# Output stages: tiles 0 to 4 regrouped by DMA and turned by VectorE, tiles 5 to 7 by TensorE

### What is the reference?

```python
def first_block(x, positions, e_g_in, e_w_in, ..., g_final):
    for layer in range(DEPTH):          # DEPTH = 2
        j = layer // 2
        if layer % 2 == 0:
            x = mla_swa_layer(x, positions, ...)    # x + (o * silu(gate)) @ w_out   (output stage 1)
        else:
            x = fox_layer(x, ...)                   # x + (o * silu(gate)) @ w_out   (output stage 2)
    return rms_norm(x, g_final)
...
def hybrid_mixer(x, w_in, ...):
    z = x @ w_in
    ...
    return mixed @ w_out                            # output stage 3
...
def memory_cross_attention(x, mem, w_q, w_kv, w_o):
    ...
    return o @ w_o                                  # output stage 4
...
def grouped_moe(x, router_w, ...):
    scores = jax.nn.sigmoid((xt @ router_w).astype(jnp.float32))
...
```

### What does the change do?

The normed tiles 0 to 4 of each stage are read back from memory, where they have been stored, into the columns of tiles 6 and 7 of `HT`, by eight DMAs of 64 KB each: partition 32q + t of the staging area holds the 128 channels of piece j, q of the tokens t, 32 + t, 64 + t and 96 + t. VectorE then turns a tile by two instructions on all 128 partitions. Tile 2p - 2 is turned behind the fourth product's add of pair p, tile 2p - 1 ahead of the second product's add of pair p + 1. Tiles 5 to 7 stay with TensorE. Stage 1 now stores its normed tiles 0 to 4 as well. The channels stand in another order in `HT` (`grouped`), so the rows of four weights are put in the same order on the host, and TensorE's transposes read every fourth column of `XN`.

```diff
                 if ready is not None:
                     P.wait_ge(*ready[half])
                 for j in range(4):
-                    k = 4 * half + j
-                    m = tr(view[:, 128 * j:128 * j + 128], src[:, 128 * k:128 * k + 128])
+                    m = tr(view[:, 128 * j:128 * j + 128], src[:, half, j])
                 m.then_inc(n.sem, 1)
 
         def rope(dst, src, tmp, t, heads):
...
                 self.sq = sq_done.block(NT) if sq else None
                 self.scaled = None if sq else sq_done.again(NT)
                 self.half = None if sq else xn_half.block(1)
-                self.by_pe = (1, 3, 5, 6, 7) if sq else tuple(range(NT))
+                self.by_pe = (5, 6, 7)
+                self.grouped = rows_grouped.block(128 * 5)
                 self.turn, self.a, self.v = x_turned.block(2 * len(self.by_pe)), ht_a.block(len(self.by_pe)), ht_v.block(NT)
                 self.proj, self.res = proj_done.block(made), res_done.block(NT)
                 self.first, n = made // 2, 4 - made // 2
...
                 m = mm(st.bank(p, i), left[:, k, :], right[:, k, :], k == 0, k == 3)
             m.then_inc(st.made.sem, 1)
 
+        def grouped(a):
+
+            return a.rearrange("p (j f k) -> p j k f", j=2, k=4)
+
         def pe_pair_turn(st, t):
             P.wait_ge(ht_a, st.a_n(t))
-            P.wait_ge(ht_v, st.v + max([i + 1 for i in st.by_pe if i < t], default=0))
+            P.wait_ge(ht_v, st.v + t)
             whole = (xn_done, st.xn + t + 1)
             halves = st.half is not None and t == NT - 1
-            turn_tile(XN[t % 2], x_turned, ready=((xn_half, st.half + 1) if halves else whole, whole))
+            turn_tile(grouped(XN[t % 2]), x_turned, ready=((xn_half, st.half + 1) if halves else whole, whole))
 
         def pe_out_pairs(st, names, before, more=None, ahead=None, late={}, begun=0, behind=None, turned=None):
 
...
                         late[p, j]()
                     if p > st.first or i >= begun:
                         pe_pair(st, p, j)
-                    if p and i == 1 and 2 * p - 2 in st.by_pe:
-                        pe_pair_turn(st, 2 * p - 2)
                     if p and i == 3:
+                        if 2 * p - 1 in st.by_pe:
+                            pe_pair_turn(st, 2 * p - 1)
+                    if p > 1 and i == 2:
+                        pe_more(2 * p - 3)
+                    if p and i == 5:
                         pe_more(2 * p - 2)
-                        pe_pair_turn(st, 2 * p - 1)
-                    if p and i == 5:
-                        pe_more(2 * p - 1)
+                        if p == 3:
+                            pe_more(5)
             if turned is not None:
                 turned()
             pe_pair_turn(st, 6)
...
                 V.wait_ge(st.passed, 5 * n + 5)
                 vec.tensor_tensor(b[:, 0:512], b[:, 0:512], zb, ADD).then_inc(res_done.sem, 1)
 
-        def dve_tile_turn(st, t, quarters):
+        def sp_regroup(st, t, stored, src, per=16):
+
+            if t >= NT - 3:
+                return
+            Y.wait_ge(d_sn[t % 2], stored[t % 2] + per * (t // 2 + 1))
+            if t >= 2:
+                Y.wait_ge(ht_v, st.v + t - 1)
+            at = 128 * (NT - 2 + t % 2)
+            rows = src[128 * t:128 * t + 128, :].rearrange("(a t) (j q e) -> q j t a e", a=4, q=4, j=2)
+            for q in range(4):
+                to = HT[32 * q:32 * q + 32, :, at:at + 128].rearrange("p (a j) e -> p j a e", j=2)
+                for j in range(2):
+                    sync.dma_start(to[:, j], rows[q, j]).then_inc(rows_grouped.sem, 16)
+
+        def dve_tile_turn(st, t):
 
             if t < 0:
                 return
-            V.wait_ge(xn_done, st.xn + t + 1)
-            for a in quarters:
-                for q in range(4):
-                    at = 128 * t + 32 * a
-                    m = vec.transpose(HT[32 * q:32 * q + 32, :, at:at + 32],
-                                      XN[t % 2][32 * a:32 * a + 32, :].rearrange("p (k q c) -> p k q c", q=4, c=32)[:, :, q, :])
-                if a == 3:
-                    m.then_inc(ht_v.sem, 1)
+            V.wait_ge(rows_grouped, st.grouped + 128 * (t + 1))
+            at = 128 * (NT - 2 + t % 2)
+            for j in range(2):
+                m = vec.transpose(HT[:, 4 * j:4 * j + 4, 128 * t:128 * t + 128].rearrange("p k (a t) -> p a k t", t=32),
+                                  HT[:, :, at:at + 128].rearrange("p (a j) (f k) -> p j a k f", j=2, k=4)[:, j])
+            m.then_inc(ht_v.sem, 1)
 
         def dve_pairs_rms(st, names, before, xb, gains, made=0):
             meet(V, before)
...
                 dve_out_sum(st, t, xb)
                 dve_out_norm(st, t, gains)
             for p in range(st.first, 4):
-                dve_tile_turn(st, 2 * p - 2, (0,))
+                dve_tile_turn(st, 2 * p - 3)
                 dve_pair(st, p, 1)
-                dve_tile_turn(st, 2 * p - 2, (1,))
                 dve_pair(st, p, 2)
-                dve_tile_turn(st, 2 * p - 2, (2, 3))
                 dve_pair(st, p, 3)
-                if p:
-                    dve_turned(st, 2 * p - 1)
+                dve_tile_turn(st, 2 * p - 2)
+                if p == 3:
+                    dve_turned(st, 5)
                 dve_pair(st, p, 4)
                 dve_out_norm(st, 2 * p, gains)
                 dve_pair(st, p, 5)
...
         g_out1 = d_g.block(16)
         x_out1 = x_block()
         s_out1 = [d.block(16 * n) for d, n in zip(d_sx, (3, 3, 2))]
+        s_rows1 = [d.block(16 * n) for d, n in zip(d_sn, (3, 2))]
         out1_over = over(res_done, xn_done, ht_a, ht_v, x_turned) + out1.over
 
         def sp_out1():
...
             for t in range(NT):
                 Y.wait_ge(res_done, out1.res + t + 1)
                 sync.dma_start(x1[128 * t:128 * t + 128, :], XB[t % 3]).then_inc(d_sx[t % 3].sem, 16)
+                if t < NT - 3:
+                    Y.wait_ge(xn_done, out1.xn + t + 1)
+                    sync.dma_start(x2[128 * t:128 * t + 128, :], XN[t % 2]).then_inc(d_sn[t % 2].sem, 16)
                 if t + 3 < NT:
-                    Y.wait_ge(xn_done, out1.xn + t + 1)
                     Y.wait_ge(d_sx[t % 3], s_out1[t % 3] + 16 * (t // 3 + 1))
                     load_tile(x[0], t + 3, out1)
+                sp_regroup(out1, t, s_rows1, x2)
 
         def stored_all(eng):
             for d, n in x1_stored:
...
                     sync.dma_start(d[128 * t:128 * t + 128, :], XN[t % 2]).then_inc(d_sn[t % 2].sem, 16)
                 if t + 3 < NT:
                     load_tile(src, t + 3, st)
+                sp_regroup(st, t, stored, dst[0], 16 * len(dst))
 
         def dve_layer_norm(st, t, gains, stored, per):
             s, buf, xn = lnst[t % 3], XB[t % 3], XN[t % 2]
             V.wait_ge(d_g, gains)
-            V.wait_ge(x_turned, st.turn + 2 * t - 2)
+            if t >= 2 and t - 2 in st.by_pe:
+                V.wait_ge(x_turned, st.turn_n(t - 2) + 2)
             if t >= 2:
                 V.wait_ge(d_sn[t % 2], stored[t % 2] + per * (t // 2))
             vs(vec.scalar_tensor_tensor(xn, buf, s[:, 12:13], GN_L, SUB, MUL))
...
                 landed(V, name)
             dve_pair_right(st)
             for p in range(4):
+                dve_tile_turn(st, 2 * p - 3)
                 dve_pair(st, p, 1)
                 dve_pair(st, p, 2)
-                if p:
-                    dve_turned(st, 2 * p - 2)
                 dve_pair(st, p, 3)
-                if p:
-                    dve_turned(st, 2 * p - 1)
+                dve_tile_turn(st, 2 * p - 2)
+                if p == 3:
+                    dve_turned(st, 5)
                 dve_pair(st, p, 4)
                 V.wait_ge(res_done, st.res + 2 * p + 1)
                 dve_layer_stats(lnst[2 * p % 3], XB[2 * p % 3])
...
             a = inputs[name].reshape(8, 128).T
         elif name == "mem_2":
             a = inputs[name][0].T
+        elif name in ("o_w_in", "w_in_2", "w_xq_2", "router_w_2"):
+            w = inputs[name]
+            a = w.reshape(-1, 128, 4, w.shape[-1]).swapaxes(1, 2).reshape(w.shape)
         elif name == "w_gate_up_2":
             a = _np.concatenate([inputs["w_gate_2"], inputs["w_up_2"]], axis=3)
         else:
```

More of the change, by code:

```diff
@@ L378, in act_tables, with natural @@
             act.activation(cosT[:, :, 16:32], tiled(kk, 8), ACT.Sin).then_inc(sin_done.sem, 1)
+        def natural(a):
+            return a.rearrange("p (j k f) -> p j k f", j=2, f=128)
         def turn_tile(src, n, b4=4, b5=5, ready=None):
@@ L1221, in act_out_squares @@
                 C.wait_ge(x_turned, st.turn_n(i - 2) + 2)
-            elif i >= 2:
-                C.wait_ge(ht_v, st.v + i - 1)
-            if stored is not None and i >= 2:
+            if i >= 2 and (i - 2 not in st.by_pe or st is not out1):
                 C.wait_ge(d_sn[i % 2], stored[i % 2] + 16 * (i // 2))
@@ L1244, in program @@
```

(33 more changed lines are left out.)

### What does the profiler show before the change?

How to read it: one execution, slowest core, us unless ns; L and a number is a source line. 1 busy time by engine, 2 the same in 40 slices (tenths; PEclk the granted TensorE clock), 3 DMA queues, 4 the chain that set the end, 5 groups by cost and what they waited for, 6 DMA issues and landing times.

```text
span 2344.6 us, 25543 instructions
## 1 busy us (share of the span) xinstructions
PE 2250.1 (96%) x9297; PEld 1287.0 (55%) x9297; DVE 1438.3 (61%) x2951; ACT 583.6 (25%) x1339; POOL 730.2 (31%) x565
## 2 busy tenths in 40 slices
PE   8899999999999999999999999999999999969995
PEld 4677656764444444444444566774465464448784
DVE  4544424556667888877868546667541144678877
ACT  2344433331223223323231211112110031100105
POOL 1000000016555565565456000001752105522225
PEclk9999999999999999999999999999999999979998
DMA  7000210032011011011025410110343022378986
GB/s 243 1 1 1 90 37 1 1 110 81 36 36 36 19 36 36 19 36 36 18 91 171 113 36 14 45 36 33 138 156 140 0 72 75 126 266 265 309 256 267
DMA packets 134972, 204.34 MB, mean 87 GB/s; under 512 B 17480, under 2 KB 75720, under 8 KB 134840
## 3 DMA queue, kind: packets, MB, share of 16 engines
q1 hardware_dynamic: 127208, 183.61, 23.2%
q0 software_dynamic: 6768, 18.80, 3.1%
q10 hardware_dynamic: 864, 0.22, 0.0%
HBM read 172.26 MB, written 36.19 MB: 89 GB/s over the span
## 4 chain that ended last, share of the span: by engine, by line
PE 68%; DVE 13%; POOL 8%; issue 7%; ACT 2%; DMA 2%; SPq 0%; POOLq 0%; DVEq 0%; ACTq 0%
PE banks L172 64%; PE banks L175 4%; POOL arena L2209 3%; DVE arena L3904 2%; DVE arena L2106 2%; DVE arena L2058 1%; DMA arena<-x_scratch 1%; DVE arena L2074 1%; POOL arena L1488 1%; DVE arena L2114 1%; POOL arena L1489 0%; POOL arena L1483 0%; POOL arena L1506 0%; POOL arena L1491 0%; DVE arena L931 0%
## 5 line engine op out<-in xcount | busy, mean ns | idle before, releaser
L172 PE MATMUL banks<-arena 128*128 128x512 f32 (+13 forms) x8203 | 2148.1, 451 | 55.4 <-DVE arena L483 10.7
L172 PEld LDWEIGHTS banks<-arena 128*128 128x128 f32 (+4 forms) x8203 | 1175.3, 182 | 966.9 <-issue 861.6
L260 POOL TENSOR_TENSOR arena<-arena 128x1 f32<-128x1 f32 (+1 forms) x93 | 78.8, 847 | 447.3 <-DVE arena L2745 311.8
L2209 POOL TENSOR_TENSOR arena<-arena 128x512 f32<-128x512 f32 (+3 forms) x160 | 167.2, 1047 | 130.9 <-issue 76.1
L1483 POOL TENSOR_TENSOR arena<-arena 128x512 f32<-128x512 f32 x4 | 9.3, 2323 | 572.5 <-PE banks L175 453.4
L175 PE MATMUL banks<-arena 128*128 128x128 f32 (+1 forms) x1000 | 146.3, 278 | 19.3 <-DMA arena<-x_scratch,slots 6.5
L175 PEld LDWEIGHTS banks<-arena 128*128 128x128 f32 (+1 forms) x1000 | 114.8, 141 | 58.5 <-issue 45.8
L2074 DVE TENSOR_TENSOR arena<-arena 128x512 f32<-128x512 f32 (+3 forms) x160 | 128.3, 863 | 23.6 <-ACT arena L1995 23.6
L3904 DVE STREAM_TRANSPOSE arena<-arena 32x256 f32<-32x256 f32 x304 | 132.4, 436 | 4.0
L2106 DVE TENSOR_TENSOR arena<-arena,banks 128x512 f32<-128x512 f32 (+4 forms) x160 | 89.6, 624 | 24.0 <-ACT banks L2013 24.0
L2195 POOL PARTITION_ALL_REDUCE arena<-arena x32 | 59.6, 1903 | 98.6 <-issue 89.0
(11 more groups left out here) (351 smaller groups left out, 1836.3 us busy)
## 6 DMA issues: line engine op xcount, KB each, us to landing
arena<-in_w_gate_up_dram SPq DMA_DIRECT2D x17, 2048.0 KB, 11.3
x_scratch<-arena SPq DMA_DIRECT2D x40, 512.0 KB, 2.9
arena<-in_w_down_dram SPq DMA_DIRECT2D x17, 1024.0 KB, 12.7
arena<-in_o_w_in_dram SPq DMA_DIRECT2D x32, 512.0 KB, 5.4
arena<-x_scratch SPq DMA_DIRECT2D x32, 512.0 KB, 6.0
arena<-in_x_dram SPq DMA_DIRECT2D x16, 512.0 KB, 7.2
arena<-in_w_in_dram SPq DMA_DIRECT2D x16, 512.0 KB, 7.2
arena<-in_w_xkv_dram SPq DMA_DIRECT2D x4, 2048.0 KB, 10.4
```

Source lines behind the costliest of these rows:

```text
L172: return pe.matmul(o, a, b, start=start, stop=stop)
L260: return pool.tensor_tensor(y, v, mhalf[:, 0:v.shape[1]], ALU.pow)
L2209: m = pool.tensor_tensor(su, sx(g, h, 0, 0)[:, 0, :] if g and c == 1 else su, s, ADD)
```

### How long did it take before?

| | |
|---|---|
| time, median of 3 runs | 2349.74 us (2349.5 to 2350.55) |
| the profiled execution: time, span | 2345.9 us, 2344.6 us |
| TensorE (PE) busy | 2250.1 us, 96% |
| VectorE (DVE) busy | 1438.3 us, 61% |
| ScalarE (ACT) busy | 583.6 us, 25% |
| GpSimd (POOL) busy | 730.2 us, 31% |
| chain that ended last | PE 68%, DVE 13%, POOL 8%, issue 7%, ACT 2%, DMA 2% |
| TensorE in the first output stage, 550 to 622 us | 72.00 of 72.00 us busy |
| TensorE in the fourth, 1994 to 2043 us | 49.00 of 49.00 us busy |

### Did it help?

The edit hardly moved the run time (+0.27%).

The changed kernel took 2356.93 us (median of 9 runs, 2355.53 to 2358.07) against 2349.74 us for the kernel before in the same series. The ratio is 1.0027, with a 95% interval of 1.0016 to 1.0037: slower by about 7 us, where 1.5 us less was forecast. The measured time lies 0.07 us inside the upper end of the range, 2357 us.

What follows compares the result with a forecast made beforehand. The prediction took TensorE to bound the kernel where the change acts: 12.3 us of turns removed and 10.8 us of new waits added gave -1.5 us, hence 2348 us, likely between 2338 and 2357 us.

Steps and rivals of the forecast that it cites:

- TensorE bounds the stages: First output stage: TensorE runs a tile pair's 56 matmul instructions in 24.20 us and enters the next turn without idle time.
- One new wait per stage, 2.7 us: Before TensorE's turn of tile 5: it waits for VectorE's add and turn of tile 4, 10.8 us in four stages.
- The price of that wait: TensorE before tile 5: the wait was charged at 2.7 us per stage, 10.8 us in four stages.
- 14 turns of 0.88 us off the path, 12.3 us: TensorE drops turns of tiles 1 and 3 in stages 1 and 2, tiles 0 to 4 in the last two.
- The regrouped reads land in time: Read-back of normed tiles: eight smaller reads, slower than one 6.0 us read, still land within some 16 us for tile 4.
- late reads: Rival: reads behind the stores land 2 to 3 us late every stage, about 2358 us; slower by over 0.2% had chance 0.25.

### Why was the prediction wrong?

The main cause of the slower time is one wait. In every output stage TensorE waited 2.76 us for VectorE's turn of tile 4 ahead of its own turn of tile 5, 11.05 us in the four stages, and in three of the four it ran at half its clock for a while behind that idle time. With this wait alone taken out and everything else of the change kept, the kernel took 2339.98 us instead of 2356.93 us, 10 us under the kernel before the change. No data needed this wait: the change rewrote the line that counts VectorE's turns ahead of TensorE's own, and by the code the old line would have asked for none of them at tile 5.

The prediction took off 12.3 us for turns that TensorE no longer makes and added 10.8 us for a new wait, -1.5 us in all; the time moved by +7.2 us.

- **TensorE bounds the stages: right.** From 578 to 613 us it had no idle time before the change. With the wait out, the sum of the four stages fell by 9.5 us.
- **One new wait per stage, 2.7 us: right, with some luck, but for a second one in the fourth stage (below).** It was read from the order of the code: TensorE's turn of tile 5 counts all of VectorE's turns ahead of it, and the last of these stands behind an add of 0.69 us that needs the product TensorE has just made. The two transposes took 2.06 us together, 0.26 us over the estimate of 1.8 us, while of the 0.2 us put for signals only some 0.05 us shows between the end of the transposes and TensorE's start (604.10 and 604.15 us). The two errors nearly cancel; the waits were 2.76, 2.76, 2.76 and 2.77 us.
- **The price of that wait: wrong, and this step failed.** The sum charged it as 10.8 us of idle time and nothing else. Behind the idle time the granted clock was 0.50, the lower of TensorE's two levels (1.2 instead of 2.4 GHz), for some 3 us in the first stage; it was 0.57 from 1294 to 1298 us in the second and 0.50 from 1732 to 1734 us in the third. In the fourth it stayed at 1.00 behind a wait of 2.77 us. From the turn of tile 5 to that of tile 6 the same number of products and transposes took 13.04, 13.06, 12.56 and 12.26 us in the four stages; before they took 11.18, 11.18, 11.17 and 12.07 us. That is 5.3 us more. With the wait taken out 5.0 us of them were gone; with the wait kept, but filled by three extra products so that only 0.22 us stayed idle, the clock held at 1.00 and 4.6 us were gone. The 0.3 us that stay without the wait go with the transposes' reads of every fourth column. The Trainium skill, "TensorE: Matmul & The Clock Gate", Part 1: The HAM clock gate, says that the throttled state is the default and that activity releases it. Read that way, idle time can cost a slow stretch behind it beside its own length, and the trace agrees in the first three stages and not in the fourth.
- **14 turns of 0.88 us off the path, 12.3 us: too much.** In stages 3 and 4 the turn of tile 0 had stood inside a wait for GpSimd: that wait was 1.09 and 0.19 us behind the turn, and 1.95 and 1.04 us without it. Two turns of the 14, some 1.7 us, were therefore free before. A further 1.4 us went to a second new wait, for tile 1 in the fourth stage, which no instruction needed: with the wait for tile 4 out, that stage was 1.7 us shorter still when this wait was out too.
- **The regrouped reads land in time: right.** VectorE waited 1.1 us for them in the whole span. They were expected to be slower than one read of 512 KB, which took 6.0 us, and were not: eight took some 3.6 us to issue and each landed 2.1 us behind its issue, under 6 us in all, an estimate. (The text put the time at which tile 4 is wanted at 602.9 us; TensorE's turn of tile 5 began at 602.05 us. Nothing hangs on the difference.) The rival that the prediction named, late reads, did not happen; that its time of 2358 us comes close to the measured one is chance.

The sum in the stages, from traces: 14 x 0.87 = 12.2 us removed; 11.05 us of waits, 5.3 us behind them, 1.7 us of turns that were free, 1.4 us for tile 1, and 1.7 us of a slow stretch in the third stage (56.87 us for what took 55.17 us with the wait out) added. That makes +9.0 us. One term goes the other way: in the second stage waits of TensorE of 0.22 us for VectorE and 1.25 us for GpSimd are gone, and one of 0.25 us for GpSimd is new, which takes 1.2 us off. From the turn of tile 6 to that of tile 7 it took 0.2 us more in all. The sum is then +8.0 us, where the stages show +8.5 us; the rest stays open. The slow stretch in the third stage stands behind a wait of 1.95 us that the kernel without the wait for tile 4 had as well, there at full clock; so it is a difference between single executions, and its cause stays open. Outside the stages, the last products for the router's scores took 3.50 us instead of 2.21 us, at a lower clock; they took 3.60 us with the wait out too, so this belongs to another part of the change, and which was not tried.

### What carries over to other kernels?

When work moves from the engine that sets the time to one with time to spare, look for the first instruction of the former that now counts the latter's progress; a wait that covers more than its data needs can cost more than the work saved. Charge an idle gap on TensorE with a possible slow stretch behind it (here 1.2 to 1.7 us behind 2.76 us of idle time in three places of four), and read the granted clock, since busy time does not show it. A piece of work that stands ahead of a wait for a third engine is free already: taking it away saves nothing.

### What did the runs show of the hardware?

A turn of eight 128x128 transposes that read every fourth column took TensorE 0.94 us (600.72 to 601.66 us without the wait), with neighbouring columns 0.88 us (602.05 to 602.93 us before).

One VectorE transpose of 128 partitions by 512 columns took 1.08 us on average and one of 32 partitions by 256 columns 0.44 us: for eight times the elements, two and a half times the time.

Half clock did not follow idle time in every case. It came in three stages of four behind waits of 2.76 us, and behind a wait of some 1.95 us for GpSimd in two of three executions (0.50 from 1674 to 1676 us in the changed kernel, 0.50 from 1671 to 1674 us with the wait filled, 1.00 with the wait out). Behind that wait for GpSimd stood products alone, so the fall does not need the transposes that stood behind the other waits. What decides between these cases was not settled.
